# Expert weights loaded as f32 rows and cast on chip, and a last stage that forms the embedding product twice

### What does this kernel compute?

```python
# 1: h = RMSNorm(x); gated conv branch + gated pooling branch; x = x + W_out(...)
# 2: expert choice, 16 experts, each takes 256 of the 2048 tokens of a sequence
    aff = softmax(einsum("bsd,de->bse", h, w_router), axis=-1)
    top_val, top_idx = lax.top_k(swapaxes(aff, 1, 2), cap)
    xg = vmap(lambda hb, ib: hb[ib])(h, top_idx)
    hid = silu(einsum("becd,edf->becf", xg, w_gate)) * einsum("becd,edf->becf", xg, w_up)
    ye = einsum("becf,efd->becd", hid, w_down) * top_val[..., None]
    # ye is added to the rows top_idx of x
# 3:
    g = sigmoid(einsum("bsd,de->bse", rms_norm(x, norm3_g), w_ple_gate) + b_ple_gate)
    e = rms_norm(einsum("bsq,qd->bsd", p, w_ple), ple_norm_g)
    x = x + g * e
return rms_norm(x, final_g)
```

### What was edited?

Stage E: the scratch tensors, the 60 conversions and the cast loads are gone. SyncE loads every expert's weights as f32 rows, 24 transfers of 512 KB each, into a ring of seven staging tiles. ACT casts the chunks of the first two experts during the top-k; later, ACT and DVE cast one chunk each between their other instructions, so that an expert's weights are cast while the one before it is computed. The staging tiles are found by placing the top-k tiles over tiles that are used later.

Stage F: `p` comes in by GpSimd's queue with a cast in the DMA. The embedding product is formed twice: once with `Wple` for the square sum only, which ACT reads from PSUM, and once with `Wpl2` (`Wple` times the norm weight), which DVE reads from PSUM. The norm goes from ACT to DVE, ACT's copy of the product is gone, and DVE does scale and gate in one instruction for each half.

```diff
-DIRECT = (0, 1, 4, 7, 10, 13)
-CONVERTED = tuple(ex for ex in range(NE) if ex not in DIRECT)
+NSTG = 7
...
     def sp_E(e):
-        for n, ex in enumerate(CONVERTED):
...
-                    e.dma_start(out=WE[sl][m][:, k, :], in_=W16[m][n, k * 128:(k + 1) * 128, :]).then_inc(s_.we[sl][m], 16)
+        for j in range(NX):
+            e.wait_ge(s_.x1st[j], 16 * n_c(NX, j, 63))
+        for n in range(24 * NE):
+            ex, m, k = n // 24, n % 24 // 8, n % 8
+            if n >= NSTG:
+                e.wait_ge(s_.ka if by_act(n - NSTG) else s_.kd, cast_count(by_act(n - NSTG), n - NSTG))
+            e.dma_start(out=stg[n % NSTG][:], in_=W32[m][ex, k * 128:(k + 1) * 128, :]).then_inc(s_.stl[n % NSTG], 16)
...
-    def convert(e, c):
...
-        e.dma_start(out=W16[m][n, hh * 512:(hh + 1) * 512, :], in_=W32[m][CONVERTED[n], hh * 512:(hh + 1) * 512, :],
-                    max_dma_last_dim=2048).then_inc(s_.cvt[n % 8], 16)
...
-        def direct(ex, m):
...
-                e.dma_start(out=WE[ex % 2][m][:, k, :], in_=W32[m][ex, k * 128:(k + 1) * 128, :]).then_inc(s_.wd[m], 16)
...
+    def cast_chunk(e, n):
+
+        ex, m, k = n // 24, n % 24 // 8, n % 8
+        e.wait_ge(s_.stl[n % NSTG], 16 * (n // NSTG + 1))
+        if by_act(n):
+            e.activation(out=WE[ex % 2][m][:, k, :], in_=stg[n % NSTG][:], func=AF.Copy).then_inc(s_.ka, 1)
+        else:
+            e.tensor_copy(out=WE[ex % 2][m][:, k, :], in_=stg[n % NSTG][:]).then_inc(s_.kd, 1)
...
+        e.wait_ge(s_.wo, 64)
+        for n in range(48):
+            cast_chunk(e, n)
...
                 e.activation(out=sge[u % 2][:], in_=psf(2 + 2 * (u % 2)), func=AF.Silu).then_inc(s_.sge, 1)
+                if 1 <= ex < NE - 1:
+                    cast_chunk(e, 24 * (ex + 1) + 2 * f + 1)
...
+                if 1 <= ex < NE - 1:
+                    cast_chunk(e, 24 * (ex + 1) + 17 + 2 * q)
...
                 e.tensor_tensor(out=hidT[:, f, :], in0=psf(3 + 2 * (u % 2)), in1=sge[u % 2][:], op=ALU.mult).then_inc(s_.hid, 1)
+                if 1 <= ex < NE - 1:
+                    cast_chunk(e, 24 * (ex + 1) + 2 * f)
...
     def pe_F(e):
...
+        def er(i):
...
+                    r = e.matmul(psf(2 + h), lhsT=pT[i % NS3][:, k * 128:(k + 1) * 128], rhs=Wple[:, k, h * 512:(h + 1) * 512],
+                                 start=(k == 0), stop=(k == 1))
...
+        def gm(i, h):
...
+                r = e.matmul(psf(be), lhsT=pT[i % NS3][:, k * 128:(k + 1) * 128], rhs=Wpl2[:, k, hs], start=(k == 0), stop=(k == 1))
...
     def act_F(e):
...
-            e.activation(out=h3[sl][:], in_=x2[sl][:], func=AF.Copy, scale=stF(i, 0, 2)).then_inc(s_.h3, 1)
...
-            e.activation(out=pbf[sl][:], in_=ptf[sl][:], func=AF.Copy).then_inc(s_.pb, 1)
...
+        def sqe(i):
...
+            e.activation(out=ej.rearrange("p (h n) -> p h n", h=2), in_=ps[:, 2:4, :], func=AF.Square, scale=1.0 / 32,
+                         accum_out=stF(i, 1, 0)).then_inc(s_.sqe, 1)
...
-                    e.activation(out=e1[sl][:, hs], in_=psf(3 + 2 * (u % 3)), func=AF.Copy).then_inc(s_.e1, 1)
...
     def dve_F(e):
...
+            e.tensor_scalar(out=h3[i % NS3][:], in0=x2[i % NS3][:], scalar1=stF(i, 0, 2), scalar2=None, op0=ALU.mult).then_inc(s_.h3, 1)
...
-                    fd.on(e.scalar_tensor_tensor(out=e1[sl][:, hs], in0=e1[sl][:, hs], scalar=stF(j, 1, 2), in1=pgb[:, hs],
-                                                 op0=ALU.mult, op1=ALU.mult))
...
-                fd.on(e.tensor_tensor(out=x3[sl][:], in0=gt[sl][:], in1=e1[sl][:], op=ALU.mult))
...
+                    e.scalar_tensor_tensor(out=ge[i % 3][:, h * 512:(h + 1) * 512], in0=psf(5 + 2 * (u % 2)), scalar=stF(i, 1, 2),
+                                           in1=gt[u % 4][:], op0=ALU.mult, op1=ALU.mult).then_inc(s_.ge, 1)
```

More of the change, by code:

```diff
@@ L85, in build @@
     WCS = dram("wc_scr", [8, 128, 8 * 384], BF16, "Internal")
-    W16 = [dram("w16_%d" % m, [len(CONVERTED), D, D], BF16, "Internal") for m in range(3)]
     W32 = (w_eg, w_eu, w_ed)
@@ L134, in __init__ @@
             self.smd, self.ex = mk("smd"), mk("ex")
-            self.cvt = ring("cvt", 8)
-            self.wd = [mk("wd%d" % m) for m in range(3)]
-            self.we = [ring("we%d_" % sl, 3) for sl in range(2)]
+            self.stl, self.ka, self.kd = ring("stl", NSTG), mk("ka"), mk("kd")
             self.at, self.ate, self.tk, self.tx = mk("at"), mk("ate"), mk("tk"), mk("tx")
@@ L145, in __init__ @@
             self.sc = ring("sc", 4)
[L147 to L154, removed]
+            self.f3, self.fx, self.fp = mk("f3"), ring("fx", NS3), ring("fp", NS3)
+            self.sqx, self.rsx, self.h3 = mk("sqx"), mk("rsx"), mk("h3")
+            self.tr3, self.h3T, self.er, self.sqe, self.rse = mk("tr3"), mk("h3T"), mk("er"), mk("sqe"), mk("rse")
+            self.fm, self.gt, self.ge, self.x3 = mk("fm"), mk("gt"), mk("ge"), mk("x3")
+            self.sqo, self.rso, self.ot, self.fd = mk("sqo"), mk("rso"), mk("ot"), mk("fd")
             self.ost = ring("ost", NS3)
@@ L220, in build @@
     SG = [zs.take("SG%d" % i, [128, 512], F32) for i in range(8)]
+    ey = Bump(nc, base, 8 * K, 16 * K)
+    ye = [ey.take("ye%d" % i, [128, D], F32) for i in range(2)]
     em = Bump(nc, base, 16 * K, 184 * K)
     WE = [[em.take("we%d_%d" % (sl, m), [128, 8, D], BF16) for m in range(3)] for sl in range(2)]
+    stg = [em.take("stg%d" % i, [128, D], F32) for i in range(NSTG)]
     xg = [em.take("xg%d" % sl, [128, 4, D], BF16) for sl in range(2)]
     xgT = em.take("xgT", [128, 8, 512], BF16)
+    hid0 = em.cur
     hidT = em.take("hidT", [128, 8, 512], BF16)
     sge = [em.take("sge%d" % i, [128, 512], F32) for i in range(2)]
[L228 to L236, removed]
+    ye0 = em.cur
+    ye += [em.take("ye%d" % i, [128, D], F32) for i in range(2, 4)]
+    eh = Bump(nc, base, hid0, hid0 + 8 * K)
+    affT = eh.take("affT", [32, S], F32)
+    ek = Bump(nc, base, ye0, ye0 + 8 * K)
+    tv = ek.take("tv", [32, CAP], F32)
+    ti = ek.take("ti", [32, CAP], U32)
+    tif = ek.take("tif", [32, CAP], F32)
+    idn = ek.take("idn", [128, 2, 32], I32)
+    idq = ek.take("idq", [128, 2, 32], I32)
+    idr = ek.take("idr", [128, 2, 32], I32)
+    idf = ek.take("idf", [128, 2, 2, 32], F32)
     wtop = Bump(nc, base, 184 * K, 207 * K)
@@ L244, in build @@
     fgb = fb.take("fgb", [128, D], F32)
-    ptf = [fb.take("ptf%d" % i, [128, 256], F32) for i in range(NS3)]
+    Wpl2 = fb.take("Wpl2", [128, 2, D], BF16)
     x2 = [fb.take("x2_%d" % i, [128, D], F32) for i in range(NS3)]
@@ L250, in build @@
     pT = [fb.take("pT%d" % i, [128, 256], BF16) for i in range(NS3)]
-    gt = [fb.take("gt%d" % i, [128, D], F32) for i in range(NS3)]
-    e1 = [fb.take("e1_%d" % i, [128, D], F32) for i in range(NS3)]
+    gt = [fb.take("gt%d" % i, [128, 512], F32) for i in range(4)]
+    ej = fb.take("ej", [128, D], BF16)
+    ge = [fb.take("ge%d" % i, [128, D], F32) for i in range(3)]
     x3 = [fb.take("x3_%d" % i, [128, D], F32) for i in range(NS3)]
@@ L338, in sp_C, with by_act, cast_count @@
                 sp_load(e, T + 4)
+    def by_act(n):
+        return n < 48 or n % 2 == 1
+    def cast_count(act, upto):
+        return len([n for n in range(upto + 1) if by_act(n) == act])
     def sp_E(e):
-        for n, ex in enumerate(CONVERTED):
[L342 to L350, removed]
-                    e.dma_start(out=WE[sl][m][:, k, :], in_=W16[m][n, k * 128:(k + 1) * 128, :]).then_inc(s_.we[sl][m], 16)
+        for j in range(NX):
[5 more added lines that the diff above has]
+            e.dma_start(out=stg[n % NSTG][:], in_=W32[m][ex, k * 128:(k + 1) * 128, :]).then_inc(s_.stl[n % NSTG], 16)
         for q in range(4):
@@ L359, in load @@
         def load(i):
-            sl = i % NS3
             if i >= NS3:
                 e.wait_ge(s_.x3, i - NS3 + 1)
[L363 to L368, removed]
+            e.dma_start(out=x2[i % NS3][:], in_=ACC[i * 128:(i + 1) * 128, :]).then_inc(s_.fx[i % NS3], 16)
+        for i in range(6):
             load(i)
         for i in range(34):
-            if i + 5 < 32:
+            if i + 5 < 32 and i >= 1:
                 load(i + 5)
@@ L390, in rstd @@
         e.tensor_tensor(out=dst, in0=mid, in1=mhalf[:, 0:1], op=ALU.pow).then_inc(sem, 1)
-    def convert(e, c):
-        n, m, hh = c // 6, c % 6 // 2, c % 2
-        if n >= 8 and c % 6 == 0:
-            e.wait_ge(s_.cvt[n % 8], 96)
-        e.dma_start(out=W16[m][n, hh * 512:(hh + 1) * 512, :], in_=W32[m][CONVERTED[n], hh * 512:(hh + 1) * 512, :],
-                    max_dma_last_dim=2048).then_inc(s_.cvt[n % 8], 16)
     def pool_setup(e):
@@ L420, in pool_A @@
                 load_w(e, Wout, w_out, 8, s_.wmix)
[L421 to L425, removed]
     def pool_B(e, s):
@@ L430, in pool_B @@
         load_w(e, WA, w_in[:, 1536:3584], 8, s_.wc)
-        for k in range(4):
-            e.wait_ge(s_.cvd, 16 * s + 4 * k + 1)
-            convert(e, 30 * s + 10 + k)
```

(199 more changed lines are left out.)

### What does the profiler show before the change?

The page is one execution under the profiler, slowest core; times in us unless marked ns, Lnnn a source line. Parts: engine busy times, 40 slices in busy tenths (PEclk is TensorE's granted clock), DMA queues, the critical chain, the costliest instruction groups (busy, mean ns, idle before and its releaser), DMA issues.

```text
span 2403.6 us, 26184 instructions; the slowest of 8 cores (2360.0 to 2403.6 us)
## 1 busy us (share of the span) xinstructions
PE 1630.3 (68%) x8680; PEld 798.8 (33%) x8680; DVE 1038.7 (43%) x1296; ACT 645.0 (27%) x1017; POOL 544.2 (23%) x739
## 2 busy tenths in 40 slices
PE   0595399953861799920002996996979969858885
PEld 0343244422431344410001442443434434423332
DVE  4463344533544144459995221221212212127777
ACT  1311133333210333310000221211212212139896
POOL 4301001123110001140001122241131413115664
PEclk9886699975975899965555998998989989979997
DMA  9999919999999469999201689789696897544442
GB/s 232 192 124 162 135 34 164 177 206 184 136 124 172 51 108 175 177 144 165 36 0 35 158 182 203 169 167 205 177 180 180 182 181 199 104 118 149 158 158 101
DMA packets 181044, 355.02 MB, mean 148 GB/s; under 512 B 15920, under 2 KB 84144, under 8 KB 180912
## 3 DMA queue, kind: packets, MB, share of 16 engines
q0 software_dynamic: 109632, 172.59, 52.1%
q1 hardware_dynamic: 71280, 180.75, 24.0%
HBM read 393.72 MB, written 144.70 MB: 224 GB/s over the span
## 4 chain that ended last, share of the span: by engine, by line
PE 52%; DMA 17%; DVE 13%; issue 5%; POOL 5%; ACT 4%; another core or an unknown queue 3%; SPq 0%; DVEq 0%; ACTq 0%; POOLq 0%
PE ps L770 13%; PE ps L782 9%; DMA xg<-h_scr,idxT 6%; PE ps L621 5%; PE ps L626 5%; PE ps L671 3%; DVE ti L1272 3%; DVE affT L1274 3%; DMA WC<-wc_scr 3%; DVE tv L1270 3%; PE ps L570 3%; PE ps L569 3%; PE ps L640 2%; PE ps L552 2%
## 5 line engine op out<-in xcount | busy, mean ns | idle before, releaser
L770 PE MATMUL ps<-xgT,we 128*128 128x512 bf16 x2048 | 446.6, 380 | 1.2 <-DVE xgT L1297 1.2
L770 PEld LDWEIGHTS ps<-xgT,we 128*128 128x128 bf16 x2048 | 200.8, 98 | 244.3 <-issue 3.9
L1308 DVE TENSOR_TENSOR hidT<-ps,sge 128x512 bf16<-128x512 f32 x128 | 88.5, 691 | 354.9 <-PE ps L770 333.1
L782 PE MATMUL ps<-we,hidT 128*128 128x512 bf16 x1024 | 226.9, 383 | 1.2 <-DVE hidT L1308 1.2
L388 POOL TENSOR_SCALAR st<-st 128x1 f32<-128x1 f32 x160 | 64.3, 402 | 694.4 <-ACT H L923 459.9
L494 POOL DMA_INDIRECT acc_scr<-ye,idxT x64 | 100.9, 1577 | 511.9 <-DVE ye L1316 500.4
L621 PE MATMUL ps<-hT,WA 128*128 128x512 bf16 x512 | 124.0, 386 | 75.3 <-DMA WA<-w_in 75.3
L954 ACT ACTIVATE sge<-ps 128x512 f32<-128x512 f32 x128 | 76.4, 597 | 360.2 <-PE ps L770 337.3
L733 PE MATMUL ps<-ident_f,tif 32*128 32x32 f32 x4 | 1.0, 394 | 235.4 <-DVE tif L1276 235.4
L390 POOL TENSOR_TENSOR st<-st,mhalf 128x1 f32<-128x1 f32 x160 | 142.3, 889 | 24.6 <-POOL st L388 1.0
L1203 DVE TENSOR_TENSOR SG<-ps,SG 128x512 f32<-128x512 f32 x64 | 44.2, 690 | 230.9 <-PE ps L640 230.9
(11 more groups left out here) (153 smaller groups left out, 2500.2 us busy)
## 6 DMA issues: line engine op xcount, KB each, us to landing
we<-w SPq DMA_DIRECT2D x240, 256.0 KB
X<-x SPq DMA_DIRECT2D x64, 512.0 KB, 13.9
w<-w_exp_gate POOLq DMA_DIRECT2D x20, 1024.0 KB, 49.5
w<-w_exp_up POOLq DMA_DIRECT2D x20, 1024.0 KB, 42.8
w<-w_exp_down POOLq DMA_DIRECT2D x20, 1024.0 KB, 54.6
acc_scr<-X SPq DMA_DIRECT2D x32, 512.0 KB, 11.9
x<-acc_scr SPq DMA_DIRECT2D x32, 512.0 KB, 3.5
out<-ot SPq DMA_DIRECT2D x32, 512.0 KB, 2.7
```

The lines of the kernel that those rows point to most:

```text
L770: r = e.matmul(psf(bk), lhsT=W[:, k, f * 128:(f + 1) * 128], rhs=xgT[:, k, :], start=(k == 0), stop=(k == 7))
L782: r = e.matmul(psf(6 + h), lhsT=hidT[:, f, q * 128:(q + 1) * 128], rhs=Wd[:, f, h * 512:(h + 1) * 512], start=(f == 0), stop=(f == 7))
L1308: e.tensor_tensor(out=hidT[:, f, :], in0=psf(3 + 2 * (u % 2)), in1=sge[u % 2][:], op=ALU.mult).then_inc(s_.hid, 1)
```

### How long did it take before?

| what | value |
|---|---|
| time, median of 3 runs (lowest to highest) | 2,398.73 us (2,386.37 to 2,404.84) |
| the profiled execution: its time / the span of its slowest core | 2,405.12 us / 2,403.6 us |
| busy: PE, DVE, ACT, POOL | 1,630.3, 1,038.7, 645.0, 544.2 us |
| experts on PE: gate and up, down, transposes | 446.6, 226.9, 43.6 us |
| PE's wait for the gathered rows, all experts | 103.5 us |
| A, B, C of both sequences | 0 to about 1,090 us |
| top-k | to about 1,300 us |
| experts | to about 2,135 us |
| last stage | to the end |
| software queue (GpSimd's): moved, share of the 16 engines' span | 172.59 MB, 52.1% |
| hardware queue (SyncE's): moved, share | 180.75 MB, 24.0% |

### What was expected?

It took transfers to bound the kernel often up to 1,090 us and in the experts, and PE the changed last stage. 2,399 - 110 - 20 - 35 gave about 2,234 us; predicted 2,235, range 2,160 to 2,330.

### What happened to the run time?

The edit cost 3.8% of the run time.

The changed kernel takes 2,495.44 us (median of 4 runs, 2,469.61 to 2,527.16) beside 2,401.78 us for the kernel before (2,386.37 to 2,429.56): ratio 1.0382, 95% interval 1.0263 to 1.0501. It is slower, where faster was forecast. Some executions of any of these kernels run with a lower granted clock on four or more of the cores and take some per cent longer: medians and ranges include them, ratios do not.

The account below looks back on a forecast made before the run.

Parts of the forecast that it names:

- three gains, 110, 20 and 35 us: Forecast savings: 110 us before the experts, 20 us in the experts, 35 us in the last stage.
- Conversions gone: Up to 1,090 us: removing 60 conversions shortens waits and saves 110 us.
- three waits: Before the experts: waits for WA (75.3 us), WC (59.0) and x on ACT (49.0); 110 of these 183 us taken.
- PE sets about 6.8 us a tile: Last stage: ACT falls to about 4.9 us, DVE to 5.6, so PE with four more matmuls sets the tile; 35 us gained.
- I take 50 us: Experts: 15.7 MB for each of 14 experts, 66 or 45 us by two rates, taken as 50; about 20 us gained.
- Most of it is plain rows: Experts: reason for 50 us, as 12.6 MB are f32 rows beside about 3.1 MB of gather and scatter.
- The casts fit into ScalarE and VectorE: Experts: 12 casts of about 1.1 us per engine and expert fit, each engine being a fifth busy.
- The rival that was named: Experts: at 236 GB/s fourteen take 66 us each, 180 us more, kernel near 2,450 us; slower by over 1% given 0.13.

### Why was the prediction wrong?

The main cause: the kernel became slower because of the order of instructions in its new last stage. The product for the statistic of the next tile stands ahead of the second half of this tile on TensorE, and the copies it needs stand behind the addition and the final scale on VectorE, so that each tile is one turn around three engines, 10.1 us in the mean, none of them more than 80% busy. With the copies put ahead of the addition and the scale, and nothing else changed, a tile took 6.59 us, the last stage 253.5 instead of 354.9 us, and the kernel 2,370.95 us, 0.9826 of the kernel before instead of 1.0382.

That order is one of two steps that failed. The forecast added up three gains, 110, 20 and 35 us. The profiled executions show 109 us gained before the experts, 100 us lost in the experts (120 us off) and 73 us lost in the last stage (108 us off). Even in the good order the kernel is far from the 2,235 us forecast, because of the experts.

- Conversions gone, 110 us gained before the experts: right in size, 109 us. It was taken as a share of three waits, for the reason that the removed transfers share queue and memory with all three. They shared the queue only with the loads of the gates' weights, whose wait vanished (75.3 us); the two other loads are issued on SyncE's queue, and their waits fell by 19 and 21 us.
- "PE sets about 6.8 us a tile", 35 us gained in the last stage: this step failed in its mechanism. The busy sums were about right: forecast were 4.9 us a tile for ScalarE and 5.6 for VectorE, measured 4.4 and 5.4, and with the other order the tile took 6.59 us and the stage 253.5 us, 28.5 less than before. But a sum of busy times per engine is the time of a tile only if the order lets the engines overlap, and the new order was in the diff: the wait of the statistic on the copies, its place ahead of the second half, and the copies at the head of VectorE's next round. Following one tile through these in-order queues gives about 9 us at full clock, an estimate from durations of the kernel before: 0.96 copies, 0.9 statistic, 2.6 second half, 0.6 sigmoid, 0.75 gate product, 1.23 addition, 1.28 scale, and some 0.1 to 0.25 us for each of the hand-overs. That is more than the 7.9 us of the kernel before, a loss. The turns that ran at full clock took 8.8 to 8.9 us, and the lower clock behind TensorE's wait made most of them 10.3 to 10.6.
- "I take 50 us" for an expert, 20 us gained: the mechanism (bound by transfers) was right, the size was not, and with it the sign. 15.7 MB in 50 us are 314 GB/s; 271 GB/s were moved, and an expert took 58.2 us. The mis-sized term is the 3.1 MB of gather and scatter: at 192 GB/s of the transfer engines' own time they hold them for 16.5 us, nearly half of what the 12.6 MB of weights take (38.0 us); for 3.7 us more neither held them. "Most of it is plain rows" counted bytes; time had to be counted. With half of each weight row left out the stage took 761.1 instead of 911.2 us, so transfers are the bound. TensorE's waits for gathered rows did shrink, from 103.5 to 31.1 us.
- The casts fit into ScalarE and VectorE: right. With half of each row left out all of them were done and TensorE was busy 91%. One took 1.05 us on ScalarE and 0.70 us on VectorE, where about 1.1 was forecast. What the forecast passed over is that a cast which waits for its transfer also holds up what stands behind it on ScalarE.
- The rival that was named (the experts at 66 us each, about 2,450 us) had the right side and half of the reason. Its 180 us should be 196 (14 times 14), with which the sum does give 2,450. That the kernel came out near it is partly luck: the experts took 58.2 us and lost 100 us, and the rest was the last stage, for which no rival was named.
- With the last stage of before kept, the kernel took 2,391.59 us, 0.992 of before. That is what the weight path is worth; with the new last stage in the good order it is 0.9826.

Still open: how much of the 192 GB/s of gather and scatter is the addition in memory and how much the sharing with the weights. And no run held the clock and changed the order alone; the lower clock's part is read from turns of the same kernel at either clock.

### What carries over to other kernels?

When work moves between engines, the busy sum of each engine is only a lower bound. Write down, for each in-order engine, what its next instruction waits for, and walk one tile around; where the walk comes back to its start, its length is the period. If no engine is full and each waits for another by turns, reorder before removing work: put what another engine waits for ahead of what nobody waits for soon. And price transfers in engine time by kind, not in bytes: here a fifth of the bytes, gathered and scattered with addition, took 30% of the transfer engines' busy time.

### What did the runs show of the hardware that was not expected?

- With a wait of TensorE of 2.0 to 2.2 us in nearly every turn, the granted clock of the last stage was 0.85. In 16 of 21 turns matmuls behind the wait ran at 1.2 GHz (eight in up to 3.41 us), later ones in the turn at 2.4 GHz (eight in 1.89 us); in 5 turns all ran at 2.4 GHz. With the copies put earlier, and no such wait, the clock was 0.95. In the kernel before, 18 of the 24 tiles from 2,163 to 2,337 us had a wait of 1.15 to 2.10 us ahead of the transposes, and behind only four of these waits did the next eight matmuls take longer than 1.89 us (3.11 to 3.32).
- Weight rows of 4 KB moved at 331 GB/s of the transfer engines' own time while all eight cores did the same, half rows of 2 KB at 298 GB/s; gather and scatter with addition at 192 and 191 GB/s beside them.
- Converting weights from memory to memory during other stages was not free: with 60 such transfers gone the transfer engines' busy share of these stages fell from 0.92 to 0.44 (0 to 1,000 us), and the experts began 109 us earlier.
